# Even mixer: pooled product tiles placed behind the next pair's sigmoid tile; ScalarE rounds the weights of the odd mixer and of each first head

**Profiler page.** How to read it: one execution, slowest core, us unless ns; L and a number is a source line. 1 busy time by engine, 2 the same in 40 slices (tenths; PEclk the granted TensorE clock), 3 DMA queues, 4 the chain that set the end, 5 groups by cost and what they waited for, 6 DMA issues and landing times.

```text
span 2658.7 us, 37718 instructions
## 1 busy us (share of the span) xinstructions
PE 2470.7 (93%) x14988; PEld 2373.1 (89%) x14988; DVE 1290.3 (49%) x1478; ACT 504.2 (19%) x922; POOL 1080.3 (41%) x735
## 2 busy tenths in 40 slices
PE   5999989897997899998999999999999996899997
PEld 5989989896997788897999999999999996798897
DVE  4899999997346223235343333332333335223223
ACT  4222223122233112204110000000000003202215
POOL 4322222221225533455444444444444446443453
PEclk9999999998998899999999999999999998999999
DMA  3111111111220313322111111111111110322331
GB/s 105 46 57 48 59 51 55 54 52 53 74 81 29 123 39 109 122 87 64 60 41 44 44 44 44 44 44 44 44 44 44 44 44 28 119 67 84 118 122 71
DMA packets 224158, 169.08 MB, mean 64 GB/s; under 512 B 10762, under 2 KB 219154, under 8 KB 224066
## 3 DMA queue, kind: packets, MB, share of 16 engines
q1 hardware_dynamic: 214080, 157.11, 19.4%
q10 hardware_dynamic: 9986, 10.68, 1.2%
HBM read 152.81 MB, written 14.93 MB: 63 GB/s over the span
## 4 chain that ended last, share of the span: by engine, by line
PE 66%; DVE 6%; POOL 5%; ACT 2%; issue 1%; DMA 1%; POOLq 0%; ACTq 0%; SPq 0%; DVEq 0%
PE PS L258 56%; PE PS L1390 2%; PE PS L1344 2%; PE PS L1429 2%; POOL norm_ACC L323 2%; POOL w_hi L178 1%; POOL w_lo L181 1%; PE PS L1398 1%; ACT a_E L1552 1%; PE PS L1369 1%; DVE a_st L1614 1%; DVE e_C L1028 1%; PE PS L2004 0%; DVE y_lo L1646 0%; PE PS L1416 0%
## 5 line engine op out<-in xcount | busy, mean ns | idle before, releaser
L178 POOL TENSOR_TENSOR w_hi<-w_raw,ones 128x512 fp32r<-128x512 f32 x288 | 395.7, 1374 | 904.4 <-PE PS L258 790.7
L258 PE MATMUL PS<-h_hi,w_hi 128*128 128x364 f32 x2880 | 642.3, 331 | 20.8 <-POOL w_lo L207 13.0
L258 PE MATMUL PS<-h_hi,w_lo 128*128 128x364 f32 x2880 | 640.0, 331 | 0.0
L258 PE MATMUL PS<-h_lo,w_hi 128*128 128x364 f32 x2880 | 637.4, 329 | 0.0
L258 PEld LDWEIGHTS PS<-h_hi,w_hi 128*128 128x128 f32 x2880 | 499.8, 189 | 25.5 <-issue 18.2
L258 PEld LDWEIGHTS PS<-h_hi,w_lo 128*128 128x128 f32 x2880 | 503.5, 189 | 0.0
L258 PEld LDWEIGHTS PS<-h_lo,w_hi 128*128 128x128 f32 x2880 | 501.4, 189 | 0.0
L207 POOL TENSOR_TENSOR w_lo<-w_raw,w_hi 128x512 fp32r<-128x512 f32 x116 | 183.7, 1600 | 590.7 <-ACT w_hi L200 590.6
L181 POOL TENSOR_TENSOR w_lo<-w_raw,w_hi 128x512 fp32r<-128x512 f32 x288 | 402.6, 1398 | 22.6
L258 PE MATMUL PS<-y_hi,w_hi 128*128 128x364 f32 x1152 | 260.7, 335 | 46.4 <-ACT e_GS L830 11.0
L258 PE MATMUL PS<-y_lo,w_hi 128*128 128x364 f32 x1152 | 258.3, 333 | 0.0
(11 more groups left out here) (223 smaller groups left out, 2481.1 us busy)
## 6 DMA issues: line engine op xcount, KB each, us to landing
w_raw<-in_w_in_odd SPq DMA_DIRECT2D x128, 256.0 KB, 2.8
w_raw<-in_w_in_even SPq DMA_DIRECT2D x80, 256.0 KB, 3.0
a_KV<-in_cache_mem_k SPq DMA_DIRECT2D x64, 256.0 KB, 4.7
a_KV<-in_cache_mem_v SPq DMA_DIRECT2D x64, 256.0 KB, 4.2
w_raw<-in_w_out_even SPq DMA_DIRECT2D x32, 256.0 KB, 3.0
w_raw<-in_w_k SPq DMA_DIRECT2D x32, 256.0 KB, 2.8
w_raw<-in_w_v SPq DMA_DIRECT2D x32, 256.0 KB, 2.8
w_raw<-in_w_q SPq DMA_DIRECT2D x32, 256.0 KB, 2.7
```

The lines of the kernel that those rows point to most:

```text
L178: c.nc.gpsimd.tensor_tensor(by_128(c.Wh[:, s, :]), by_128(c.Wraw[:, s % RAW, :]), ones, ALU.mult).then_inc(self.w_hi, 1)
L258: mm = pe.matmul(ps[:, q, 0:PART], w, a[:, q * PART:(q + 1) * PART], start=first and n == 0, stop=last and n == 2)
```

**Starting point.**

| what | value |
|---|---|
| median of 3 runs | 2669.75 us (2664.6 to 2671.64) |
| profiled execution, its own time | 2660.45 us |
| its span | 2658.7 us |
| TensorE matmul busy | 2470.7 us, 93% |
| VectorE, ScalarE, GpSimd busy | 1290.3, 504.2, 1080.3 us |
| mean granted TensorE clock | 0.973 |
| VectorE busy from 140 to 560 us (even mixer) | 401.2 of 420 us |
| TensorE busy from 1400 to 1950 us (odd mixer loop) | 549.9 of 550 us |
| TensorE busy from 840 to 910 us (start of the first attention) | 54.2 of 70 us, clock 0.88 |
| GpSimd busy in the same stretch | 55.4 us |

**Task.**

```python
# layer 0: even mixer, attention to memory; layer 1: odd mixer, attention to memory
def even_mixer(h, ...):
    a_in, a_gate, b_val, b_glu, b_gate = split(h @ w_in)            # 5 x 1024 columns
    a = mean_over_windows(a_in, (2, 4, 8, 16)) - a_in               # one window per 256 channels
    a = einsum('btgc,gce->btge', a, pool_w) * pool_scale            # the "pool" tiles
    a = a * silu(a_gate)
    v = b_val * sigmoid(b_glu)                                      # sigmoid: the "glu" tiles
    c = causal_dwconv(v, conv_w) + conv_b                           # width 31
    c = silu(layernorm(c, ln_g, ln_b)) * silu(b_gate)
    return concat([a, c]) @ w_out

def odd_mixer(h, ...):
    gb, gc, xv, g = split(h @ w_in)                                 # 4 x 2048 columns
    return (gb * causal_dwconv(gc * xv, short_w) * silu(g)) @ w_out # width 3

def cross_attend(h, k, v, w_q, w_o): ...                            # 4 heads of 256, 256 memory rows
x = x + mixer(rmsnorm(x)); x = x + cross_attend(rmsnorm(x), k, v, w_q, w_o)
```

**Modification.**

- Even mixer: the two pool tiles of a pair come behind the glu tile of the next pair, and not ahead of it; VectorE takes their results at steps 36 and 40 of the convolution in place of 24 and 28.
- Even mixer's end: the last pair's gated blocks go to buffers of their own (`Y2h`, `Y2l`), made between output tiles 5, 6 and 7 of the pair before. These buffers lie over the cached keys' place, whose loads now wait for the even mixer's end.
- Load stage: the parameter rows are transposed last, not behind the first tile.
- Odd mixer, first head of each attention, and at each border to the next norm: ScalarE rounds the weights, GpSimd only subtracts. In later heads GpSimd does both, as before.
- Odd mixer: the last tile is multiplied into the product last; the multiplications by the row scale and the gate come ahead of it.

```diff
     for g in range(4):
-        order += [(n, 2 * g) for n in ("glu", "val", "ain", "agate")]
+        order += [("glu", 2 * g)]
+        if g:
+            order += [("pool", 2 * g - 2), ("pool", 2 * g - 1)]
+        order += [(n, 2 * g) for n in ("val", "ain", "agate")]
...
         order += [(n, 2 * g + 1) for n in ("glu", "val", "ain", "agate")]
-        order += [("pool", 2 * g), ("pool", 2 * g + 1)]
+    order += [("pool", 6), ("pool", 7)]
...
-                    conv(j, at, 24)
+                    conv(j, at, 36)
                     ya(j - 1)
-                    conv(j, 24, 28)
+                    conv(j, 36, 40)
                     y_low(j - 1, j - 1)
                     dve.wait_ge(y_lo, j)
                     ya(j)
-                    conv(j, 28, 32)
+                    conv(j, 40, 44)
                     y_low(j, j)
...
             evacuate(("glu", j), SG[:, :], ACT.Sigmoid)
+            if j % 2 == 0 and j:
+                highs_behind(("pool", j - 1))
+                ya_high(j - 2)
+                ya_high(j - 1)
...
+                if g == 2 and k in (5, 6):
+                    gate(k + 1)
+                    y_low(k + 1, KD + k + 1)
...
# load stage, TensorE
-            if t == 0:
-                turn_prm()
-            else:
+            if t:
                 turn_h(t - 1)
         turn_h(tiles - 1)
+        pe.wait_ge(lo, 2 * (tiles - 1))
+        turn_prm()
...
# norm, ScalarE and GpSimd at a border
+    def scalar(self, act, n, row, G, u, wait_chunk):
+        for k in range(KD):
+            wait_chunk(k)
+            self.high(act, n, k, row)
+            if k == 1:
+                act.wait_ge(G.w_hi, u)
+            if k % 2:
+                G.high(act, u + k // 2, u + k // 2)
+            self.square(act, n, k)
...
-        G.split_at(pool, u)
+        G.low(pool, u, u)
         self.add_square(pool, n, 1)
-        G.split_at(pool, u + 1)
+        G.low(pool, u + 1, u + 1)
         self.add_square(pool, n, 2)
         self.add_square(pool, n, 3)
...
# attention, first head, ScalarE
             if first:
+                highs(h, range(4, 8))
+                keep(h, first, "k")
+                highs(h, (8, 9))
+                norm.roots(act, n)
+                highs(h, (10, 11))
                 keep(h, first, "v")
                 for q in range(3):
                     norm.rows(act, n, q)
+                highs(h, range(12, 16))
...
# odd mixer, ScalarE, in the order of its waits
+            highs(u, (4, 5))
+            highs(u, (6, 7))
+            highs(u, (8, 9))
+            highs(u, (10, 11))
+            if not first and not odd:
+                highs(u, (12, 13, 14))
+            act.wait_ge(G.freed[1], read(t, 3))
             nc.scalar.activation(c.Yh[:, odd, :], CV[:, odd, :], ACT.Copy).then_inc(y_hi, 1)
+            if not first and not odd:
+                highs(u, (15,))
...
# odd mixer, VectorE
-            dve.wait_ge(G.half, tile_done(u, 3))
-            v.tensor_tensor(parts(CV[:, odd, :]), group(c, 1)[:, :, 0:PART], parts(CV[:, odd, :]),
-                            ALU.mult).then_inc(G.freed[1], 1)
-            dve.wait_ge(G.freed[1], read(t, 3))
             v.tensor_tensor(CV[:, odd, :], CV[:, odd, :], c.R[:, :], ALU.mult).then_inc(mixed, 1)
             dve.wait_ge(mixed, j + 1)
             dve.wait_ge(silu, j + 1)
             v.tensor_tensor(CV[:, odd, :], CV[:, odd, :], GS[:, :], ALU.mult).then_inc(y_done, 1)
+            dve.wait_ge(y_done, j + 1)
+            dve.wait_ge(G.half, tile_done(u, 3))
+            v.tensor_tensor(parts(CV[:, odd, :]), group(c, 1)[:, :, 0:PART], parts(CV[:, odd, :]),
+                            ALU.mult).then_inc(G.freed[1], 1)
```

More of the change, by code:

```diff
@@ L100, in place @@
     c.VN = persistent(c, "a_VN", [P, 2, HD], F32)
-    c.st = persistent(c, "a_st", [P, 16], F32)
-    c.attention_rows = c.at
     c.MTh = persistent(c, "a_MTh", [P, KD, MEM], F32R)
@@ L108, in place @@
     c.KV = persistent(c, "a_KV", [P, NB, 2 * HD], F32)
+    c.at = at
+    c.Y2h = persistent(c, "y2_hi", [P, 2, TP], F32R)
+    c.Y2l = persistent(c, "y2_lo", [P, 2, TP], F32R)
     c.at = c.y_hi_at
@@ L113, in place @@
     c.KTS = persistent(c, "a_KTS", [P, QUADS, 2 * MEM], F32)
+    c.st = persistent(c, "a_st", [P, 16], F32)
 def persistent(c, name, shape, dtype):
@@ L169, in load, with high @@
                      src).then_inc(self.raw_in[slot % RAW], 16)
-    def split_one(self, pool, raw_count, u, s, used):
+    def high(self, act, u, slot):
         c = self.c
-        pool.wait_ge(self.raw_in[s % RAW], raw_count)
-        pool.wait_ge(self.half, used)
+        act.wait_ge(self.raw_in[slot % RAW], u * 8 + 16 - 8 * (slot % RAW))
+        if not isinstance(u, int) or u >= SPLIT:
+            act.wait_ge(self.half, u * 2 + 2 - 2 * SPLIT)
+        c.nc.scalar.activation(c.Wh[:, slot % SPLIT, :], c.Wraw[:, slot % RAW, :], ACT.Copy).then_inc(self.w_hi, 1)
@@ new lines, in low, with low_rest, both @@
+    def low(self, pool, u, slot):
+        c = self.c
+        pool.wait_ge(self.w_hi, u + 1)
+        c.nc.gpsimd.tensor_tensor(c.Wl[:, slot % SPLIT, :], c.Wraw[:, slot % RAW, :], c.Wh[:, slot % SPLIT, :].bitcast(F32),
+                                  ALU.subtract).then_inc(self.w_split, 1)
+    def low_rest(self, pool, u0, units):
+        with pool.Fori(u0 // SPLIT + 1, (u0 + units) // SPLIT) as i:
+            for m in range(SPLIT):
+                self.low(pool, i * SPLIT + m, m)
+    def both(self, pool, u0, units):
+        c = self.c
@@ L176, in split_one @@
         by_128 = lambda ap: ap.rearrange("p (a n) -> p a n", n=P)
         ones = c.ones[:, :].unsqueeze(1).to_broadcast([P, UNIT // P, P])
[L178 to L208, removed]
+        with pool.Fori(u0 // SPLIT, (u0 + units) // SPLIT) as i:
+            for m in range(SPLIT):
+                pool.wait_ge(self.raw_in[m % RAW], i * 32 + 16 * (m // RAW + 1))
+                pool.wait_ge(self.half, i * 8 + 2 * m - 6)
+                c.nc.gpsimd.tensor_tensor(by_128(c.Wh[:, m, :]), by_128(c.Wraw[:, m % RAW, :]), ones,
+                                          ALU.mult).then_inc(self.w_hi, 1)
+                self.low(pool, i * SPLIT + m, m)
@@ L326, in gpsimd @@
     def gpsimd(self, pool, n, G, u):
-        G.split_at(pool, u)
+        G.low(pool, u, u)
         self.add_square(pool, n, 1)
-        G.split_at(pool, u + 1)
+        G.low(pool, u + 1, u + 1)
         self.add_square(pool, n, 2)
         self.add_square(pool, n, 3)
-        G.split_at(pool, u + 2)
+        G.low(pool, u + 2, u + 2)
         self.add_square(pool, n, 4)
         self.add_square(pool, n, 5)
-        G.split_at(pool, u + 3)
+        G.low(pool, u + 3, u + 3)
         self.add_square(pool, n, 6)
@@ L531, in turn_h @@
             pe.wait_ge(scaled, t + 1)
-            if t == 1:
-                pe.wait_ge(prm_copied, 2)
             if t >= 2:
@@ L581, in scalar @@
             if i == tiles - 1:
[L582 to L585, removed]
+                G.high(act, 0, 0)
+                G.high(act, 1, 1)
+        G.high(act, 2, 2)
+        G.high(act, 3, 3)
     def vector(dve):
@@ L605, in vector @@
                     v.tensor_copy(columns(c.X, i, h), turned(0, i, h)).then_inc(x_copied["dve"], 1)
[L606 to L610, removed]
             t = i - LAG
@@ L616, in vector @@
                                     ALU.subtract).then_inc(lo, 1)
+        for h in range(2):
+            dve.wait_ge(prm_turned, h + 1)
+            v.tensor_copy(c.prm[:, 4 * h:4 * h + 4, :],
+                          c.PS[:, 6 + h, 0:4 * ROWS].rearrange("p (k n) -> p k n", k=4)).then_inc(prm_copied, 1)
     c.wait_first_input = wait_ready
+    c.wait_parameters = lambda e: e.wait_ge(prm_copied, 2)
     return Stage(sync, gpsimd, tensor, scalar, vector)
@@ L749, in gpsimd @@
     def gpsimd(pool):
-        G.low_all(pool, UNITS)
+        for u in range(SPLIT):
+            G.low(pool, u, u)
+        G.low_rest(pool, 0, UNITS)
         norm.gpsimd(pool, 0, G, UNITS)
@@ L770, in history @@
                 pe.wait_ge(hist_copied, 2 * j)
+            else:
+                c.wait_parameters(pe)
             if j >= 2:
@@ L812, in tensor @@
                     pe.wait_ge(G.w_split, u + 1)
-                Ah, Al = (Mh, Ml) if kind == "pool" else (c.Yh, c.Yl)
+                Ah, Al = (Mh, Ml) if kind == "pool" else (c.Y2h, c.Y2l) if tile[:2] == ("outb", 3) else (c.Yh, c.Yl)
                 G.pair_tile(pe, u, k % 2, n % 2, before, Ah, Al)
@@ L824, in highs_behind @@
             for u in range(made[0], min(last_unit[tile] + SPLIT + 1, UNITS)):
-                G.high(act, u)
+                G.high(act, u, u)
                 made[0] = u + 1
@@ L884, in scalar @@
         for j in range(KD):
[L885 to L888, removed]
             if j % 2 and j > 1:
@@ L916, in yb_high @@
             act.wait_ge(yb, j + 1)
-            wait_result(act, ("outb", j // 2 - 1, KD - 1) if j >= 2 else ("outa", 3, KD - 1))
```

(52 more changed lines are left out.)

**After the run.** Change in run time: -0.24%.

The changed kernel took 2661.47 us (median of 20 runs, 2657.67 to 2667.9), the kernel before 2668.36 us in the same comparison (20 runs, 2663.71 to 2671.66). The ratio is 0.9976, 95% interval 0.9969 to 0.9983. So the kernel is faster by about 7 us, where 38 us were forecast.

A forecast was written before the change was run, and what follows sets the result against it. TensorE and VectorE were taken as nearly full in the even mixer, TensorE as the limit elsewhere. Terms 8 + 5 + 8 + 18 + 3 = 42 us, taken as 38 since border gains meet the next wait: 2632 us, range 2612 to 2652.

The forecast's parts named there:

- Even mixer, forecast 8 us gained: Even mixer: moved product tiles cover TensorE's 22 us of waits; about 8 us count, the rest grows the wait at the sums.
- Load stage, forecast 5: Ahead of the first tile: parameter rows turned last remove a 9.7 us wait; late inputs and transposes leave 5 us gained.
- Wait ahead of the last output pair, forecast 8: Even mixer's end: the 9.7 us wait on low parts goes with the second buffer and earlier gate product, gaining 8 us.
- Two attention starts, forecast 18: Attention starts: ScalarE taking the rounding frees GpSimd's queue, cutting 25.3 us of weight waits by 9 us each, 18 in all.
- End of the odd mixer, forecast 3: Odd mixer's end: one multiply less behind the last tile gives 3 us.
- Odd mixer's loop, forecast nothing: Odd loop: TensorE is already full, so moving the rounding there gives nothing.
- the strongest way to the other side: Odd loop: in-order ScalarE makes about 120 units 0.5 us late, adding 60 us, about 2690 us; chance of slower 0.04.

**Why the prediction was right or wrong.**

Forecast were 2632 us, a gain of 38 from five terms. The direction was right and the range (2612 to 2652) was missed: the gain was 6.9 us. The main cause is two terms. The even mixer was to gain 8 us and lost 7 to 8. The move of roundings to ScalarE, with the shorter end of the odd mixer, was to gain 21 us and gained 9.5, and most of that at a place that was not forecast, so that half is luck and not the forecast mechanism. Behind both stands the same thing: ScalarE works in order, and its new order delayed what TensorE and VectorE wait for.

**Even mixer, forecast 8 us gained; measured 7 to 8 lost.** With the tile order and the steps of before put back, and all else changed, the kernel took 2653.5 us against 2661.5. The step that failed was that VectorE's waits (6.8 us for the evacuated pooling input) would go once the product tiles moved. They didn't (6.6 us): VectorE multiplies the value tile, runs 14 steps and then needs the pooling input, and between the two TensorE has one tile of 12 us and ScalarE an evacuation of 1.1 us; where the product tiles stand doesn't touch that. In their place the move made new waits for the engine that sets the end: 6.7 us for the product's high part, which stands on ScalarE behind a weight rounding (2.6 before), and 6.1 for the last square (2.0 before). With the order put back they are 2.5 and 2.3. The forecast had seen that most of TensorE's 22 us would only come back at the sums. It had not asked what VectorE would wait for in the new order.

**The last pair.** The steps moved from 24 and 28 to 36 and 40 for this pair too, though its product tiles stayed where they were. TensorE waited 8.7 us for the read of a product tile, the gate tiles and their evacuations came later, and behind them on ScalarE the last square. With this pair's steps early again, the wait of VectorE for that square fell from 4.5 to 0.3 us.

**Load stage, forecast 5; measured 3 to 4.** With the parameter rows last and nothing else changed the kernel took 2663.2 us against 2667.1, and the even mixer's first multiply came 3.0 us earlier. The 9.7 us wait went, and 5.3 us of it returned as waits for the DMA of the input rows. The mechanism was right, the size off by little.

**Wait ahead of the last output pair, forecast 8; the wait fell by 1.5, and no time was gained that the runs can tell.** It went from 9.7 to 8.2 us. The second buffer freed the write, but not the order: the high part stood on ScalarE behind a weight rounding that waits for the very tiles which the buffer was to be free of. With the high parts taken first the wait was 4.0 us.

**Two attention starts, forecast 18; nothing clear at either.** From the last output pair of the mixer to the first query eviction the kernel took 84.9 us before and 84.5 after at the first start, and 84.4 and 85.5 at the second. GpSimd was freed as forecast: it was busy 55.4 of 70 us before, and 37.5 in the same stretch of the changed kernel (9.4 us later, as the stage begins later). But the time wasn't GpSimd's alone to give. Three roundings of 2.3 to 2.4 us went from between its norm additions, and the last addition came only 1.6 us earlier after the pair's start (43.4 against 45.0): the first began 1.2 us later, and lasted 3.6 us and not 2.6, and GpSimd then waited for ScalarE:

```profile
852.54 1.96 POOL L185 TENSOR_TENSOR w_lo<-w_raw,w_hi 128x512 fp32r<-128x512 f32 x1 [2.85 <-ACT w_hi L179]
```

That rounding stood on ScalarE behind a high part and a square, and the square itself had waited 2.5 us for GpSimd's addition. Behind the last addition 1.1 us were lost at the first start and 4.1 at the second, since the square roots and the value tile's evacuation stood behind roundings that wait for weight loads. With these two ahead of the roundings, the way from the last addition to the first query eviction fell from 41.1 to 38.8 us and from 43.1 to 38.4, and the kernel took 2656.4 us.

**End of the odd mixer, forecast 3; the wait fell from 7.2 to 6.0 us.** The forecast counted one multiplication less behind the last tile. Two were taken out, which had lasted 1.3 and 2.2 us. But ScalarE now made the high part behind two weight roundings, so that VectorE waited 2.6 us for it and not 1.2, and the low part behind it, beside GpSimd's subtractions, took 2.2 us and not 1.3:

```profile
2209.91 1.15 ACT L179 ACTIVATE w_hi<-w_raw 128x512 fp32r<-128x512 f32 x2 [1.02 <-issue]
2210.97 1.10 ACT L1892 ACTIVATE y_hi<-odd_CV 128x1092 fp32r<-128x1092 f32 x1
```

```profile
2212.10 2.17 DVE L1961 TENSOR_TENSOR y_lo<-odd_CV,y_hi 128x1092 fp32r<-128x1092 f32 x1 [2.63 <-ACT y_hi L1892]
```

**Odd mixer's loop, forecast nothing; measured nothing.** 888.9 us before, 889.2 after. The roundings cost nothing there either, so the strongest way to the other side, late units in the loop, did not come.

**Not forecast: about 5.5 us behind the first start, and 2.8 behind the second.** From the first query eviction to the odd mixer's first eviction it took 371.0 us before and 365.4 after; with the roundings moved and the even mixer, load stage and last output pair as before, 365.4 too. It has two sources. From the attention's last query eviction to the odd mixer it took 93.1 us and not 95.0 to 96.5. And the first head took less: its third query eviction (the next head's first) came 72.6 us after its first, and with GpSimd rounding 76.1 and 74.5. Of this, 0.6 us is a shorter wait of TensorE for the second query eviction (1.5 and not 2.1). A small copy on VectorE (128x64), which lies between the two evictions, lasted 1.29 us while GpSimd rounded and subtracted without a gap, and 0.67 us beside the end of one subtraction, where 0.2 is the usual. The rest goes with TensorE's clock: the head took 72.6 us in every trace that has a granted clock of 1.00 throughout it, and longer in every trace that has less in a part of it (1.00 is 2.4 GHz; at 0.86 most of a stretch is at 2.4 and the rest at 1.2). What lowers it is open. It is not the rounding engine alone: with GpSimd rounding it was 0.86 in the first 12 us of the first head, but 1.00 there in the second attention and 0.83 in the 12 us behind; and with ScalarE rounding it was 1.00 in the first 12 us everywhere, but 0.86 in the 24 us behind in the kernel that makes the last high parts first, whose head took 74.4 us.

The Trainium skill, page "GPSIMD Engine Reference", section "1. Specifications", says that GpSimd shares its SBUF interfaces with VectorE, with contention for VectorE instructions in a two-port mode or with two SBUF inputs. The copy's 1.29 against 0.67 and 0.2 us fits that; no run here isolated it.

By the timed runs the terms come out as follows: roundings alone gave 9.5 us, parameters last 3.9, the even reorder took 6.6 to 8.0; the sum is 5.4 to 6.8, and the changed kernel gained 6.9. The second buffer was not run alone. The kernel with the roundings, the parameters and that buffer changed had a ratio of 0.9952 to the kernel before, and the ratios of roundings alone and parameters alone multiply to 0.9951, so nothing is left for it.

**What to carry to other kernels.**

Before a tile is moved to cover a wait, list what the engine that sets the stage's end waits for, and ask of each wait whether the move touches it; a wait between two tiles that keep their distance stays. When work goes from a full engine to an idle one, the idle engine's order counts, not its busy share: put what others wait for (evacuations, square roots, high parts) ahead of work that itself waits for a load or for a free slot. A second buffer helps only if each instruction that fills it also stands ahead of the waits for the first.

**What the runs showed of the hardware.**

- Rounding 128x512 values took 624 ns on ScalarE and 1290 on GpSimd in the changed kernel; in the kernel before it took GpSimd 1374 ns in the mean, and 2.3 to 2.4 us for three roundings between norm additions at a border.
- TensorE's granted clock in the first head of the first attention was 0.86 with GpSimd rounding and 1.00 with ScalarE rounding, in windows of 12 us from the first query eviction. The columns are the stretch, its length, busy time and instructions of PE, PEld, DVE, ACT and POOL, the granted clock, DMA share and GB/s. First the kernel with only the parameters last (GpSimd rounds), then that with the roundings alone (ScalarE rounds):

```profile
908.40:920.40 12.00, 9.54 (x59) 7.21 (x57) 7.86 (x13) 3.99 (x9) 5.04 (x4) 0.86 0.23 67
```

```profile
911.60:923.60 12.00, 9.74 (x71) 7.69 (x71) 8.33 (x15) 6.21 (x14) 2.55 (x2) 1.00 0.27 88
```

  TensorE is busy for like times, but does 71 instructions in place of 59. The wait for the second query eviction at the start of this stretch was 0.6 us longer in the first; that this is the cause of the lower clock was not tested by itself. In the second attention the same windows had 1.00 with either engine rounding, so the engine alone doesn't decide it.
